# The projection of the layer embedding formed inside the last sample stream instead of beside the gate product

### What is the reference?

```python
def mixer_output(x, m_out, a_out, p, w_out, ple_proj, ple_norm, ple_gate):
    h = x + jnp.concatenate([m_out, a_out.astype(x.dtype)], axis=-1) @ w_out
    gate = jax.nn.sigmoid(rms_norm(h, ple_norm) @ ple_gate)
    return h + gate * (p @ ple_proj)
```

### Which lines change?

`p @ ple_proj` is no longer formed in `project_out`. It is formed in the last sample stream (b = 7), as 32 pieces of 6 matmuls (16 column tiles, two halves of the rows). They stand where the products of ones stood, one more stands before each step j = 1 to 8 of the values, and the rest come after the last `gather`. GpSimd's queue loads `p` in the stream before, then `ple_proj` in slices of two column tiles, four slices ahead of the last quarter of the pages. ScalarE makes the high parts (`raise_proj`) and copies each piece from PSUM into one of three staging rows (`take`), VectorE makes the low parts (`lower_proj`). GpSimd's queue stores each finished tile to DRAM, and after the last store it loads the prompt rows of three feature tiles whose slots were the staging rows. `project_out` reads the tiles back from DRAM, three ahead. A line of "..." marks what is left out.

```diff
+        p_in = over("s_p_in", [P, 2, T], B.region_at, F32)
+        plo, phi = over("s_p_lo", [P, 2, T], B.region_at), over("s_p_hi", [P, 2, T], B.region_at + 8 * T)
+        jhi, jlo = (over(n, [P, 2, 2, P], B.wlo_at + 2048 * i) for i, n in enumerate(("s_proj_hi", "s_proj_lo")))
+        proj = [x.rearrange("p k c -> p (k c)")[:, 512 * i:512 * i + 512].rearrange("p (k c) -> p k c", k=2)
+                for x in (B.out_raw[:, 4], B.out_spare) for i in range(2)]
+        proj_of = lambda t: proj[(t // 2) % 4][:, :, (t % 2) * P:(t % 2 + 1) * P]
+        pp_stage = lambda t: B.slots[:, 7 + t % 3, :]
...
+                if i == 2:
+                    continue
...
+            pieces = [0]
+
+            def piece():
+                t, y = pieces[0] // 2, pieces[0] % 2
+                if y == 0:
+                    pe.wait_ge(jlo_done, t + 1)
+                if t == 0 and y == 0:
+                    pe.wait_ge(plo_done, 1)
+                if t:
+                    pe.wait_ge(pp_out, 2 * t - 1 + y)
+                for k in range(2):
+                    for i, (w, f) in enumerate(((jhi, phi), (jhi, plo), (jlo, phi))):
+                        last = mm(pHW[y][:, 0:HALF], w[:, t % 2, k, :], f[:, k, y * HALF:(y + 1) * HALF],
+                                  start=k == 0 and i == 0, stop=k == 1 and i == 2)
+                last.then_inc(pp_done, 1)
+                pieces[0] += 1
+
             def unfilled(b, n):
                 if b == NB - 1:
-                    keep_running(nc, B, pW, n)
+                    for _ in range(n):
+                        piece()
...
             def keys_turned(b):
-                unfilled(b, 6)
+                unfilled(b, 4)
...
             def compressed_turned(b):
-                unfilled(b, 3)
+                unfilled(b, 2)
...
             def turned(b, j):
-                if j == 0:
-                    unfilled(b, 3)
+                unfilled(b, 2 if j == 0 else 1)
...
             gather(NB - 1)
-            keep_running(nc, B, pW, 4)
+            unfilled(NB - 1, 2 * KD - pieces[0])
...
+            taken, raised = [0], [0]
+
+            def take(b, n):
+                if b < NB - 1:
+                    return
+                for _ in range(n):
+                    t, y = taken[0] // 2, taken[0] % 2
+                    act.wait_ge(pp_done, taken[0] + 1)
+                    if y == 0 and t >= 3:
+                        act.wait_ge(pp_stored[t % 3], 16 * (t // 3))
+                    s_.activation(pp_stage(t)[:, y * HALF:(y + 1) * HALF], pHW[y][:, 0:HALF], ACT.Copy).then_inc(pp_out, 1)
+                    taken[0] += 1
+
+            def raise_proj(b):
+                t = raised[0]
+                if b < NB - 1 or t >= KD:
+                    return
+                act.wait_ge(proj_in[(t // 2) % 4], 16 * (t // 8 + 1))
+                if t >= 2:
+                    act.wait_ge(pp_done, 2 * t - 2)
+                s_.activation(jhi[:, t % 2], proj_of(t), ACT.Copy).then_inc(jhi_done, 1)
+                raised[0] += 1
+
             for part in range(3):
                 sigmoid(0, part)
             for b in range(NB):
                 c = b + 1
+                raise_proj(b)
+                raise_proj(b)
                 act.wait_ge(wm_ready, b + 1)
...
+                take(b, 2)
...
+                if b == NB - 2:
+                    act.wait_ge(p_read, 16)
+                    s_.activation(phi, p_in, ACT.Copy).then_inc(phi_done, 1)
...
+                    if j >= 1:
+                        take(b, 1)
+                        if j % 2 == 1:
+                            raise_proj(b)
+            while taken[0] < 2 * KD:
+                take(NB - 1, 1)
+                if taken[0] % 2 == 1:
+                    raise_proj(NB - 1)
...
+            lowered = [0]
+
+            def lower_proj(b):
+                t = lowered[0]
+                if b < NB - 1 or t >= KD:
+                    return
+                dve.wait_ge(jhi_done, t + 1)
+                v.tensor_tensor(jlo[:, t % 2], proj_of(t), jhi[:, t % 2].bitcast(F32), ALU.subtract).then_inc(jlo_done, 1)
+                lowered[0] += 1
...
                     gathered(b - 1)
+                lower_proj(b)
+                lower_proj(b)
                 dve.wait_ge(kc_copied, 2 * b + 1)
...
+                    if b == NB - 2 and j == 1:
+                        dve.wait_ge(phi_done, 1)
+                        v.tensor_tensor(plo, p_in, phi.bitcast(F32), ALU.subtract).then_inc(plo_done, 1)
+                    if j % 2 == 1:
+                        lower_proj(b)
...
+            lower_proj(NB - 1)
             gathered(NB - 1)
             dve.wait_ge(out_ready, NB)
             v.tensor_copy(B.feat_first[1][:, TP:T], az[:, 0])
-            v.tensor_copy(B.slots[:, 7:14, TP:T], az[:, 1:8])
+            v.tensor_copy(B.slots[:, 10:14, TP:T], az[:, 4:8])
+            while lowered[0] < KD:
+                lower_proj(NB - 1)
+            for i in range(3):
+                dve.wait_ge(pp_stored[i], 16 * ((KD + 2 - i) // 3))
+            v.tensor_copy(B.slots[:, 7:10, TP:T], az[:, 1:4])
...
+            proj_view = a["ple_proj"].rearrange("(k p) n -> p k n", p=P)
+
+            def load_proj(n):
+                if n >= 4:
+                    pool.wait_ge(jlo_done, 2 * n - 6)
+                pool.dma_start(proj[n % 4], proj_view[:, :, n * 2 * P:(n + 1) * 2 * P]).then_inc(proj_in[n % 4], 16)
+
             for b in range(NB - 1):
+                if b == NB - 2:
+                    pool.wait_ge(B.h_done, 2 * NU)
+                    pool.dma_start(p_in, a["p_fm"]).then_inc(p_read, 16)
                 pool.wait_ge(pv_done, PARTS * b + 4)
                 load_kv(pool, b + 1, 1)
+                if b == NB - 2:
+                    pool.wait_ge(hid_ready, NB)
+                    for n in range(4):
+                        load_proj(n)
                 pool.wait_ge(pv_done, PARTS * (b + 1))
                 load_kv(pool, b + 1, 3)
+            for t in range(KD):
+                pool.wait_ge(pp_out, 2 * t + 2)
+                pool.dma_start(B.pp_dram[t], pp_stage(t)).then_inc(pp_stored[t % 3], 16)
+                if t % 2 == 1 and t // 2 + 4 < KD // 2:
+                    load_proj(t // 2 + 4)
+            for i in range(3):
+                pool.wait_ge(pp_stored[i], 16 * ((KD + 2 - i) // 3))
+            pool.dma_start(B.slots[:, 7:10, 0:TP], B.cat_dram[9:12, :, 0:TP].rearrange("k p t -> p k t")).then_inc(B.cat_in[4], 16)
...
+            def load_pp(jj):
+                if jj >= KD:
+                    return
+                if jj >= 3:
+                    sp.wait_ge(multiplied, jj - 2)
+                sp.dma_start(pp[:, jj % 3, :], B.pp_dram[jj]).then_inc(pp_in[jj % 3], 16)
...
-            def projected(jj):
-                pe.wait_ge(jhi_done, jj + 1)
-                pe.wait_ge(jlo_done, jj + 1)
-                if jj == 0:
-                    pe.wait_ge(phi_done, 1)
-                    pe.wait_ge(plo_done, 1)
-                else:
-                    pe.wait_ge(y_ready, jj)
-                for k in range(2):
-                    for i, (w, f) in enumerate(((jhi, phi), (jhi, plo), (jlo, phi))):
-                        for x, cols in enumerate(halves):
-                            nc.tensor.matmul(pp[:, x], w[:, k, :], f[:, k, cols], start=k == 0 and i == 0, stop=k == 1 and i == 2)
...
-                    if k == 3 * KD // 4 - 1:
-                        projected(jj)
...
-                    if jj < KD:
-                        act.wait_ge(unit_done, q)
-                        proj_high(jj)
...
-                    step(v.tensor_tensor(halved(g), halved(g), pp, ALU.mult))
+                    dve.wait_ge(pp_in[j % 3], 16 * (j // 3 + 1))
+                    v.tensor_tensor(g, g, pp[:, j % 3, :], ALU.mult).then_inc(multiplied, 1)
+                    dve.wait_ge(multiplied, jj)
                     v.tensor_tensor(h(j), h(j), g, ALU.add).then_inc(y_ready, 1)
-                    proj_low(jj)
...
```

More of the change, by code:

```diff
@@ L2192, in attend_samples @@
         x_ready, xa_done, out_ready = sem("s_x"), sem("s_xa"), sem("s_outr")
+        over = lambda n, s, at, d=F32R: nc.alloc_sbuf_tensor_at(n, s, d, offset=at)[:]
+        HALF = T // 2
+        p_in = over("s_p_in", [P, 2, T], B.region_at, F32)
[5 more added lines that the diff above has]
+        pp_stage = lambda t: B.slots[:, 7 + t % 3, :]
+        proj_in, pp_stored = [sem(f"s_proj_in{i}") for i in range(4)], [sem(f"s_pp_st{i}") for i in range(3)]
+        p_read, phi_done, plo_done, jhi_done, jlo_done, pp_done, pp_out = (sem(n) for n in (
+            "s_p_read", "s_phi", "s_plo", "s_jhi", "s_jlo", "s_pp", "s_ppo"))
         act_step, dve_step, pool_step = sem("s_act_step"), sem("s_dve_step"), sem("s_pool_step")
@@ L2724, in project_out @@
         late_at = mix_at + 4 * MIX
[L2725 to L2730, removed]
+        rstd = over("o_rstd", [P, T], late_at, F32)
+        gate = over("o_gate", [P, 2, T], late_at + 4 * T, F32)
```

(41 more changed lines are left out.)

### What did one profiled run look like?

How to read it: one execution, slowest core, us unless ns; L and a number is a source line. 1 busy time by engine, 2 the same in 40 slices (tenths; PEclk the granted TensorE clock), 3 DMA queues, 4 the chain that set the end, 5 groups by cost and what they waited for, 6 DMA issues and landing times. The chain is left out here.

```text
span 1946.0 us, 38886 instructions
## 1 busy us (share of the span) xinstructions
PE 1851.2 (95%) x14559; PEld 1607.4 (83%) x14559; DVE 1248.6 (64%) x2224; ACT 942.0 (48%) x1830; POOL 114.7 (6%) x250
## 2 busy tenths in 40 slices
PE   7999999999999899978999988999998999999998
PEld 6999999999999756666767665666655999999998
DVE  6977778877765454447787764555555877753332
ACT  8555555444443333336778863343424444443222
POOL 0000000000000211100000001222111000000000
PEclk9999999999999999989999998999999999999999
DMA  5344554333476525344444449999877344443331
GB/s 190 122 144 154 163 158 160 100 111 112 131 211 168 192 102 205 111 152 148 148 134 155 151 137 326 316 330 333 326 287 280 104 151 137 150 129 105 95 100 36
DMA packets 157804, 329.19 MB, mean 169 GB/s; under 512 B 35757, under 2 KB 56878, under 8 KB 155058
## 3 DMA queue, kind: packets, MB, share of 16 engines
q1 hardware_dynamic: 144504, 288.42, 45.2%
q0 software_dynamic: 11520, 37.76, 5.3%
q10 hardware_dynamic: 1594, 0.53, 0.1%
HBM read 288.42 MB, written 46.49 MB: 172 GB/s over the span
## 5 line engine op out<-in xcount | busy, mean ns | idle before, releaser
L415 PE MATMUL mm<-x_hi,w_hi 128*128 128x288 f32 x640 | 192.5, 301 | 0.0
L415 PE MATMUL mm<-x_hi,w_lo 128*128 128x288 f32 x640 | 188.4, 294 | 0.0
L415 PE MATMUL mm<-x_lo,w_hi 128*128 128x288 f32 x640 | 188.4, 294 | 0.0
L3132 DVE TENSOR_TENSOR o_w_lo<-wide,o_w_hi 128x1024 fp32r<-128x1024 f32 x80 | 97.8, 1224 | 126.0 <-ACT o_w_hi L2999 125.4
L478 ACT ACTIVATE w_hi<-region 128x1024 fp32r<-128x1024 f32 x96 | 101.5, 1058 | 152.5 <-PE mm L415 97.2
L664 DVE TENSOR_TENSOR w_lo<-region,w_hi 128x1024 fp32r<-128x1024 f32 x96 | 117.3, 1222 | 74.1 <-ACT w_hi L478 73.0
L2999 ACT ACTIVATE o_w_hi<-wide 128x1024 fp32r<-128x1024 f32 x80 | 84.4, 1058 | 147.3 <-PE o_mm L2876 114.0
L415 PE MATMUL mm<-mixed_hi,w_hi 128*128 128x288 f32 x480 | 141.8, 295 | 0.0
L415 PE MATMUL mm<-mixed_lo,w_hi 128*128 128x288 f32 x480 | 141.6, 295 | 0.0
L415 PE MATMUL mm<-mixed_hi,w_lo 128*128 128x288 f32 x480 | 141.2, 294 | 0.0
L2876 PE MATMUL o_mm<-o_feat_hi,o_w_hi 128*128 128x288 f32 x640 | 137.4, 296 | 0.3 <-DVE o_feat_lo L3254 0.3
(11 more groups left out here) (536 smaller groups left out, 4771.6 us busy)
## 6 DMA issues: line engine op xcount, KB each, us to landing
wide<-pages SPq DMA_DIRECT2D x256, 256.0 KB, 4.9
region<-w_in SPq DMA_DIRECT2D x76, 512.0 KB, 3.7
s_kv<-pages POOLq DMA_DIRECT2D x128, 256.0 KB, 7.5
s_kv<-pages SPq DMA_DIRECT2D x128, 256.0 KB, 7.2
wide<-w_o SPq DMA_DIRECT2D x64, 512.0 KB, 4.0
fresh<-w_in SPq DMA_DIRECT2D x20, 512.0 KB, 4.1
m_state<-state SPq DMA_DIRECT2D x4, 2056.0 KB, 11.3
s_wnd<-win_pages SPq DMA_DIRECT2D x8, 1024.0 KB, 10.4
```

Source lines behind the costliest of these rows:

```text
L415: last = nc.tensor.matmul(dst, w[:, q % RING, kk, :], f[:, kk, :], start=kk == 0 and i == 0, stop=kk == HK - 1 and i == 2)
L3132: v.tensor_tensor(wlo[q % RING], src, whi[:, q % RING].bitcast(F32), ALU.subtract).then_inc(wlo_done, 1)
```

### How fast was the old version?

| what | value |
|---|---|
| median of the timed runs | 1950.98 us |
| the profiled execution's own time | 1947.98 us |
| its span in the trace | 1946.0 us |
| granted TensorE clock, mean of the span | 0.986 of full speed |
| TensorE busy (matmul) | 1851.2 us (95%) |
| VectorE busy | 1248.6 us (64%) |
| ScalarE busy | 942.0 us (48%) |
| GpSimd busy | 114.7 us (6%) |
| last sample stream, first matmul to the end of its last `gather` | 1474.28 to about 1515.8 us |
| first matmul of the output projection | 1521.71 us |

### What was predicted before the run?

TensorE was taken to bound the output projection; 6.4 + 8.8 + 4 + 7 + 3 = 29.2 us added against 25.6 us removed, about 4 us slower: 1955 us, range 1943 to 1965.

### Did it help?

Run time went up by 1.0%.

The changed kernel takes 1971.77 us (median of four runs, 1968.67 to 1974.17) against 1951.45 us before (four runs): a ratio of 1.0101, 95% interval 1.0082 to 1.012, so 20.3 us or 1.0% slower. The profiled execution took 1974.17 us, its span is 1972.6 us, and the mean granted clock is 0.978, against 0.986 before.

What follows compares the result with a forecast made beforehand.

Steps and rivals of the forecast that it cites:

- The saving: Output projection's tail: taking 12 matmuls, 1.60 us, out of each of 16 column tiles gives back 25.6 us.
- The cost: Last sample stream and stage end: moved pieces, end, front wait, copies and splits add 29.2 us in all.
- The wait for the first slice of the projection: Before the last stream's window softmax: ScalarE must split a slice issued behind eight pages, landing near 1485; 7 us.
- Copies, splits and stores between the dependent steps: Last stream: ScalarE's and VectorE's copies and splits, and stores queued behind pages, add perhaps 3 us.
- The eight pieces between the steps of the values: Last stream's values: TensorE has no pauses there, so eight pieces of 0.80 us lengthen the path by 6.4 us.
- The eleven pieces behind the last gather: After the last gather: 11 pieces find no pause and the stage only waits for them; 8.8 us.
- The end of the stage: Behind the last piece: its copy, the last store (2.5 us) and a wait before the barrier; about 4 us.
- The forecast's strongest way to the other side: Last stream: slice lands early, waits absorb copies and splits; only 19.2 us added, 1944.6 us; faster overall given 0.30.

### Why was the prediction wrong?

The direction was right, the size was not: 1955 us with a range of 1943 to 1965 was forecast, 1971.77 us was measured. The saving held: taking 12 matmuls of the projection out of each of 16 column tiles was to give 25.6 us, and the trace shows 25.85. The cost was put at 29.2 us and is 47.6. Of the 18.4 us between, 6.85 lie at the end of the stage, 3.7 in the pieces behind the last gather, 3.6 in the wait for the first slice and 4.3 in the rest. The main cause of the outcome is three waits that the move put on the path: two for transfers that GpSimd issues behind pages (the first slice, and the store of the first tile), and one at the stage's barrier. With all three taken away (the splits read a tile that was already in SBUF, the first three tiles were not stored, and the reload went to SyncE's queue) the kernel took 1953.48 us, +4.2 us against before in place of +20.3. What is then left of the added work takes back all that the tail saved. With 160 of the 192 moved matmuls left out and the waits kept, it still took 1969.11 us; there TensorE, idle more, was granted half its clock over long stretches (0.50 from 1486 to 1510 us), so this does not show that the matmuls are free.

- **The wait for the first slice of the projection, put at 7 us.** It was 10.57 us (the window softmax 15.09 us into the stream, not 4.52). The mechanism was right: the slice stood behind eight pages. The step that was mis-sized is the landing time: the pages' 7.1 us were used, but a slice took 10.4 us, with 372 GB/s moving. The Trainium skill states in "DMA: Bandwidth & Descriptors", section "Issuing engines are not separate DMA queues", that transfers from different issuing engines run on the same 16 DMA engines and interleave. The trace agrees: from 1478 to 1510 us the transfers of GpSimd's and SyncE's queues together took all of their time, 54.2% and 46.8%. What the prediction missed is that this wait was not alone: with it removed, the kernel took 1971.34 us, because the staging row then waited 12.10 us for a store in the same queue. Only when the first three tiles were not stored either did the scores come 12.0 us earlier. How much of the two waits is the order of GpSimd's queue and how much the load of the DMA engines stays open.
- **Copies, splits and stores between the dependent steps, put at 3 us.** They cost 4.94 us, of which 3.75 were the wait for the store of the first tile. This and the waits between the steps of the values make the term too small.
- **The eight pieces between the steps of the values, put at 6.4 us.** The stretch with them grew by 8.75 us. Besides the 6.4 us of matmuls, TensorE waits 0.53 us for a low part at every second step, four times in all, which the 3 us above were to pay as well.
- **The eleven pieces behind the last gather, put at 8.8 us.** They took 12.4 us (1545.98 to 1558.40). The failed step is that they were counted as matmuls back to back; each tile goes through ScalarE's copy, ScalarE's split and VectorE's low part first, 2.33 us a tile. The path grew by 12.47 us from the last values to the end of the last piece, 1.35 of them ahead of the gather.
- **The end of the stage, put at 4 us.** It cost 10.85 us: 3.52 for the last store and the copy, 6.46 at the barrier and 0.87 in the start of the next stage. The failed step is that the barrier was left out: GpSimd issues a reload of 768 KB right before it, and the stage did not end until 3.4 us after that reload had landed. With the reload on SyncE's queue the gap fell from 8.2 to 3.1 us; on top of the two removed waits this took the kernel from 1962.12 to 1953.48 us.
- **The forecast's strongest way to the other side, 1944.6 us,** asked for a slice that lands early and for copies and splits that the stream's waits absorb. With the waits on the queue and the reload removed, the kernel still took 1953.48 us, 0.19% above before: the pieces behind the scores are not hidden, and pages of the last stream then hold the scores for 2.97 us.

What stays open is how the rest of the end would do with splits made further ahead; that was not tried. Why executions differ by some microseconds before the last stream was not found either.

### What carries over to other kernels?

Work moved from a busy stage into the pauses of another is free only as far as the pauses reach: count the pieces that fall behind the last pause, and give each its whole chain of copies and splits, not its matmuls alone. A new load or store put behind a backlog of transfers waits for it, and removing the first wait that shows may only move the time to the next one behind the same backlog. Look at what each engine has under way when it reaches a barrier, GpSimd's transfers above all.

### What did the runs show of the hardware?

- A transfer issued by GpSimd just ahead of the barrier held it until after the landing: 8.2 us of gap, the reload landing 4.9 us after its issue at 1561.83, and the next stage starting at 1570.12. The same transfer issued by SyncE did not: the next stage started 0.9 us before it landed. In all executions with the reload on GpSimd's queue the gap was 7.8 to 8.2 us, in the two with it on SyncE's queue 2.9 and 3.1 us. What part of such a transfer the barrier waits for is not shown.
- TensorE, idle from 1558.40 us on, was granted half its clock (1.2 GHz) when the next stage began, so the twelve matmuls of ones took 4.32 to 5.46 us in the runs, against 2.83 before. The wait for the first slice did the same: after 9.44 us without a matmul, 0.50 was granted from 1490 to 1498 us, and the first matmuls of the pieces followed each other 0.24 us apart, later ones 0.13. The windows of the stage's end in the kernel after show the first of these (us; busy us of PE, PEld, DVE, ACT, POOL; granted clock, DMA share, GB/s):

```profile
1560.00:1565.00 5.00, 0.00 (x0) 0.00 (x0) 0.35 (x1) 0.00 (x0) 0.76 (x1) 0.80 0.46 142
1565.00:1570.00 5.00, 0.00 (x0) 0.00 (x0) 0.00 (x0) 0.00 (x0) 0.00 (x0) 0.50 0.19 76
1570.00:1575.00 5.00, 4.88 (x17) 4.16 (x18) 3.75 (x5) 4.84 (x8) 0.00 (x0) 0.67 0.01 3
```
